# Experts' gate and up products with the weights as the stationary operand, and rooms by rank

**Profiler page.** One profiled execution on the slowest core, in us unless ns is written; L12 is line 12 of the kernel. 1 busy time (PEld: TensorE's weight loads), 2 busy tenths in 40 slices (PEclk: granted clock), 3 DMA queues, 4 the chain that ended last, 5 costly groups with the idle time before them and its releaser, 6 DMA issues.

```text
span 712.0 us, 11891 instructions
## 1 busy us (share of the span) xinstructions
PE 675.1 (95%) x4927; PEld 398.6 (56%) x4927; DVE 243.4 (34%) x524; ACT 149.8 (21%) x326; POOL 151.5 (21%) x183
## 2 busy tenths in 40 slices
PE   3899999999999999999879999999999999999985
PEld 3557546565447775544575546566546654665432
DVE  5310099900225873332475211110111011101196
ACT  6112100111156771121301111101101110111032
POOL 5127930900033631213010300000100010001500
PEclk9999999999999999999989999999999999999998
DMA  9994760608967003390693899979999999999713
GB/s 327 388 326 73 235 233 1 237 0 345 300 243 302 10 1 120 133 339 29 220 372 118 284 374 382 392 267 418 391 385 399 417 378 382 391 420 360 251 74 142
DMA packets 50855, 186.17 MB, mean 261 GB/s; under 512 B 7200, under 2 KB 9785, under 8 KB 46576
## 3 DMA queue, kind: packets, MB, share of 16 engines
q1 hardware_dynamic: 43568, 163.18, 61.1%
q0 software_dynamic: 7120, 22.17, 9.3%
q10 hardware_dynamic: 112, 0.04, 0.0%
HBM read 163.13 MB, written 22.31 MB: 260 GB/s over the span
## 4 chain that ended last, share of the span: by engine, by line
PE 88%; DMA 5%; DVE 3%; issue 1%; ACT 1%; SPq 0%; POOL 0%; DVEq 0%; ACTq 0%
PE bank L1871 12%; PE bank L1580 12%; PE bank L1878 10%; PE bank L1704 10%; PE bank L1903 5%; PE bank L1894 5%; PE bank L1643 5%; DMA slots<-in_w_ada 4%; PE bank L1585 4%; PE bank L1523 3%; PE bank L1886 3%; PE bank L1541 3%; PE bank L1738 2%; PE bank L1858 2%; PE bank L1911 2%; PE bank L2037 1%
## 5 line engine op out<-in xcount | busy, mean ns | idle before, releaser
L1580 PE MATMUL bank<-ra,slots 128*128 128x512 f32 x192 | 83.3, 594 | 0.4 <-DVE ra L918 0.4
L1871 PE MATMUL bank<-rb,rc 128*128 128x512 f32 x160 | 70.2, 595 | 0.0
L1704 PE MATMUL bank<-slots,rc 128*128 128x512 f32 x160 | 69.9, 593 | 0.0
L1254 DVE TENSOR_TENSOR rc<-re,bank 128x256 f32<-128x256 f32 (+1 forms) x32 | 10.2, 359 | 160.8 <-PE bank L1878 88.4
L1580 PEld LDWEIGHTS bank<-ra,slots 128*128 128x128 f32 x192 | 36.1, 190 | 45.6 <-issue 44.6
L1463 POOL COPY gi<-ridx 128x1 uint32<-128x1 uint32 x16 | 2.9, 184 | 248.7 <-PE bank L1858 223.3
L581 ACT ACTIVATE rb<-bank 128x512 f32<-128x512 f32 (+1 forms) x64 | 30.3, 524 | 109.5 <-PE bank L1580 49.7
L933 DVE SCALAR_TENSOR_TENSOR re<-re,cwT 128x670 f32<-128x670 f32 x60 | 52.3, 948 | 0.0
L1871 PEld LDWEIGHTS bank<-rb,rc 128*128 128x128 f32 x160 | 30.0, 190 | 37.3 <-issue 37.2
L1878 PE MATMUL bank<-slots,rc 128*64 128x256 f32 x448 | 50.6, 381 | 0.0
L1704 PEld LDWEIGHTS bank<-slots,rc 128*128 128x128 f32 x160 | 29.9, 190 | 34.9 <-issue 34.9
(11 more groups left out here) (322 smaller groups left out, 960.9 us busy)
## 6 DMA issues: line engine op xcount, KB each, us to landing
slots<-in_w_ada SPq DMA_DIRECT2D x10, 2048.0 KB, 12.6
slots<-in_moe_w_gate SPq DMA_DIRECT2D x8, 2048.0 KB, 12.5
rb<-in_moe_w_gate SPq DMA_DIRECT2D x8, 2048.0 KB, 11.8
slots<-in_moe_w_up SPq DMA_DIRECT2D x8, 2048.0 KB, 13.5
slots<-in_moe_w_down SPq DMA_DIRECT2D x8, 2048.0 KB, 13.8
rb<-in_moe_w_up SPq DMA_DIRECT2D x8, 2048.0 KB, 13.1
rb<-in_moe_w_down SPq DMA_DIRECT2D x8, 2048.0 KB, 11.3
scratch_yd<-rb SPq DMA_DIRECT2D x1, 7680.0 KB, 21.2
```

The costliest lines, as they stand in the source:

```text
L1580: ins = mm(b[:, :], w[:, k, m * P:(m + 1) * P], hT[:, k, 0:NLAT], start=k == 0, stop=k == KD - 1)
L1704: ins = mm(b[:, :], mT[:, k, i * P:(i + 1) * P], wo[k // 4][:, k % 4, 512 * hf:512 * hf + 512], start=k == 4, stop=k == 3)
L1871: ins = mm(bank[2 + q][:, :], rows[:, k, :], w[:, k, :], start=k == 0, stop=k == KD - 1)
```

**Old kernel.**

| of the profiled execution | |
|---|---|
| its own span | 712.0 us |
| median of the timed runs | 714.11 us |
| PE busy | 675.1 us (95%) |
| PE weight load busy | 398.6 us (56%) |
| DVE busy | 243.4 us (34%) |
| ACT busy | 149.8 us (21%) |
| chain that ended last | PE 88%, DMA 5%, DVE 3% |
| transfers | 186.17 MB, mean 261 GB/s |

**Computes.**

```python
D_MODEL = 1024
N_EXPERTS = 16
TOP_K = 2
D_FF = 512
...
    _, idx = lax.top_k(jnp.where(in_group, sel, -jnp.inf), TOP_K)
    wsel = jnp.take_along_axis(aff, idx, axis=-1)
    wsel = wsel / jnp.sum(wsel, axis=-1, keepdims=True)
    gate = jnp.sum(jax.nn.one_hot(idx, N_EXPERTS, dtype=jnp.float32) * wsel[..., None], axis=1)
    hid = jax.nn.silu(jnp.einsum('td,edf->tef', t, w_gate)) * jnp.einsum('td,edf->tef', t, w_up)
    y = jnp.einsum('tef,efd->td', hid * gate[:, :, None].astype(hid.dtype), w_down)
```

**Patch.** Gate and up are now computed turned: the weights are the stationary operand and the tokens move, as many columns as the room has rows. With a room of 128 or more a piece of weights is 128 columns wide; under 128 it is two pieces of 64 columns, in two column groups; at 64 or less four of 32. Each of the 16 experts takes 64 such pieces of 128 columns, in either form. The product of silu(gate) and up comes out with the hidden features on the partitions, so hid is written straight into hidT and is not turned. Gate now uses PSUM banks 2 and 3, up banks 6 and 7. The rooms become 128, 128, 160, 120, 108, 104, 96, 96, 80, 76, 72, 60, 56, 48, 44, 40. The down product keeps its three forms (128, 96 or 64 rows, by `held`); the room of rank 11, 96 before and 60 now, takes the form of 64. The second gate and up pass over the 32 "more" rows becomes part of the first.

```diff
-CAP = [P] * 6 + [96] * 6 + [64] * 4
+CAP = [P, P, P, 120, 108, 104, 96, 96, 80, 76, 72, 60, 56, 48, 44, 40]
...
+def held(c):
+
+    return P if c > 96 else 96 if c > 64 else 64
...
+    def halves(ap, n):
+
+        return ap[:, 0:2 * n].rearrange("p (f n) -> p f n", f=2)
...
             wide = turn(i, b) == WTILE
-            if wide:
+            n = c + EXTRA * wide
+            ge(act, "hid_done", i * 4 + (2 * b - 2))
+            for h in range(2):
+                act.wait_ge(S["gu_full"], i * 8 + (4 * b + h + 1))
+                if wide:
+                    sc.activation(gs2[:, 2 * h:2 * h + 2], halves(bank[2 + h], n)[:, :, P:n], ACT.Silu)
+                sc.activation(halves(gs[:, b, 2 * c * h:], c), halves(bank[2 + h], n)[:, :, 0:c],
+                              ACT.Silu).then_inc(S["silu_done"], 1)
+            xt_out(i + b, 1 - b)
+            if turn(i, b) == WTILE - 1:
                 act.wait_ge(S["more_xt"], 1)
-                sc.activation(xt2, bank[0][:, 0:256].rearrange("p (k n) -> p k n", k=KD), ACT.Copy).then_inc(S["more_xt_evac"], 1)
-            act.wait_ge(S["gu_full"], i * 4 + (2 * b + 1))
-            ge(act, "hid_done", i * 4 + (2 * b - 2))
-            w = 512 if c == P else 4 * c
-            sc.activation(gs[:, b, 0:w], bank[2][:, 0:w], ACT.Silu).then_inc(S["silu_done"], 1)
-            if wide:
-                sc.activation(gs2, bank[0][:, 0:P], ACT.Silu).then_inc(S["more_silu"], 1)
-            xt_out(i + b, 1 - b)
+                sc.activation(xt[:, 1 - b, :, P:P + EXTRA], bank[0][:, 0:256].rearrange("p (k n) -> p k n", k=KD),
+                              ACT.Copy).then_inc(S["more_xt_evac"], 1)
...
-            act.wait_ge(S["hidT_full"], i * 4 + (2 * b + 1))
-            ge(act, "y_full", i * 4 + (2 * b - 2))
-            w = 128 if c == 64 else 256
-            sc.activation(hidT[:, b, 0:w], bank[6][:, 0:w], ACT.Copy).then_inc(S["hidT_evac_a"], 1)
...
+        link(v.tensor_tensor(pairs, order.unsqueeze(2).to_broadcast([P, 14, 14]),
+                             K("iota")[:, 0:14].unsqueeze(1).to_broadcast([P, 14, 14]), ALU.is_equal))
+        link(v.tensor_tensor(pairs, pairs, K("caps").unsqueeze(1).to_broadcast([P, 14, 14]), ALU.mult))
+        link(v.tensor_reduce(capy[:, 2:NE], pairs, AX.X, ALU.add))
+        link(v.memset(capy[:, 0:2], float(P)))
...
-            dve.wait_ge(S["silu_done"], i * 2 + (b + 1))
-            dve.wait_ge(S["gu_full"], i * 4 + (2 * b + 2))
-            ge(dve, "hidT_full", i * 4 + (2 * b - 2))
-            for cols in {P: (slice(0, 256), slice(256, 512)), 96: (slice(0, 256), slice(256, 384)),
-                         64: (slice(0, 128), slice(128, 256))}[c]:
-                v.tensor_tensor(hid[:, b, cols], gs[:, b, cols], bank[3][:, cols], ALU.mult).then_inc(S["hid_done"], 1)
-            if turn(i, b) == WTILE:
-                dve.wait_ge(S["more_silu"], 1)
-                v.tensor_tensor(hid2, gs2, bank[1][:, 0:P], ALU.mult).then_inc(S["more_hid"], 1)
+            wide = turn(i, b) == WTILE
+            n = c + EXTRA * wide
+            ge(dve, "y_full", i * 4 + (2 * b - 2))
+            for h in range(2):
+                dve.wait_ge(S["silu_done"], i * 4 + (2 * b + h + 1))
+                dve.wait_ge(S["gu_full"], i * 8 + (4 * b + h + 3))
+                if wide:
+                    v.tensor_tensor(hidT2[:, 2 * h:2 * h + 2], gs2[:, 2 * h:2 * h + 2], halves(bank[6 + h], n)[:, :, P:n], ALU.mult)
+                v.tensor_tensor(hidT[:, b, 2 * h:2 * h + 2, 0:c], halves(gs[:, b, 2 * c * h:], c),
+                                halves(bank[6 + h], n)[:, :, 0:c], ALU.mult).then_inc(S["hid_done"], 1)
...
-            dve.wait_ge(S["hidT_full"], i * 4 + (2 * b + 2))
-            ge(dve, "y_full", i * 4 + (2 * b - 2))
-            a, w = {P: (256, 256), 96: (256, 128), 64: (128, 128)}[c]
-            v.tensor_copy(hidT[:, b, a:a + w], bank[7][:, 0:w]).then_inc(S["hidT_evac_d"], 1)
-            if turn(i, b) == WTILE:
-                v.tensor_copy(hidT2, bank[7][:, 256:384]).then_inc(S["more_hidT_evac"], 1)
...
+        def gate_up(q, w, rows, n):
+
+            parts = 1 if n >= P else 2 if n > 64 else 4
+            m = P // parts
+            for h in range(2):
+                for f in range(2):
+                    for k in range(KD):
+                        for a in range(parts):
+                            o = (2 * h + f) * P + a * m
+                            ins = mm(bank[q + h][a * m:a * m + m, f * n:f * n + n], w[:, k, o:o + m], rows[:, k, 0:n],
+                                     start=k == 0, stop=k == KD - 1)
+                ins.then_inc(S["gu_full"], 1)
+
...
+                    ins = mm(to[64 * h:64 * h + 64, 0:w], ht[:, f, 0:64], wd[:, f, 512 * h + a:512 * h + a + w],
+                             start=f == 0, stop=f == FC - 1)
...
+                    ins = mm(to[32 * h:32 * h + 32, 0:256], ht[:, f], wd[:, f, 256 * h:256 * h + 256],
...
+            n = c + EXTRA * wide
             w = weights(i, b, 0)
             pe.wait_ge(S["xt_evac_a"], i * 2 + (b + 1))
             pe.wait_ge(S["xt_evac_d"], i * 2 + (b + 1))
             if wide:
-                pe.wait_ge(S["more_in"], 16)
-                for q in range(KD):
-                    ins = nc.tensor.transpose(bank[0][:, EXTRA * q:EXTRA * q + EXTRA], xg2[:, q:D:KD],
-                                              ident[0:EXTRA, 0:EXTRA])
-                ins.then_inc(S["more_xt"], 1)
-            ge(pe, "hid_done", i * 4 + 2 * b)
-            if c == P:
-                ins = gate_up_rows(0, w, rows)
-                if wide:
-                    pe.wait_ge(S["more_xt_evac"], 1)
-                    ins = gate_up_more(0, w)
-                ins.then_inc(S["gu_full"], 1)
-                w = weights(i, b, 1)
-                ins = gate_up_rows(1, w, rows)
-                if wide:
-                    ins = gate_up_more(1, w)
-                ins.then_inc(S["gu_full"], 1)
-            elif c == 96:
-                gate_up_halves(0, w, rows)
-                gate_up_quarters(0, w, rows).then_inc(S["gu_full"], 1)
-                w = weights(i, b, 1)
-                gate_up_quarters(1, w, rows)
-                gate_up_halves(1, w, rows).then_inc(S["gu_full"], 1)
-            else:
-                gate_up_halves(0, w, rows).then_inc(S["gu_full"], 1)
-                w = weights(i, b, 1)
-                gate_up_halves(1, w, rows).then_inc(S["gu_full"], 1)
+                pe.wait_ge(S["more_xt_evac"], 1)
+            if turn(i, b) == WTILE + 1:
+                pe.wait_ge(S["more_y_evac"], 1)
+            gate_up(2, w, rows, n)
+            gate_up(6, weights(i, b, 1), rows, n)
             if turn(i, b) == 0:
                 table()
                 b_ = take("gateT")
                 pe.wait_ge(S["mod_ready"], 8)
                 give(nc.tensor.transpose(b_[0:16, 0:P], mod[:, 5, :, :].rearrange("p s k -> p (s k)"), ident))
-            if wide:
-                pe.wait_ge(S["more_silu"], 1)
             xT(i + b, 1 - b, 0)
...
-            ge(pe, "hidT_evac_a", i * 2 + b)
-            ge(pe, "hidT_evac_d", i * 2 + b)
-            for hf in range(2):
-                pe.wait_ge(S["hid_done"], i * 4 + (2 * b + hf + 1))
-                for n, f in enumerate({P: ((0, 1), (2, 3)), 96: ((0, 1), (2,)), 64: ((0,), (1,))}[c][hf]):
-                    ins = nc.tensor.transpose(bank[6 + hf][:, n * P:(n + 1) * P], hid[:, b, f * P:(f + 1) * P], ident)
-                if wide and hf == 1:
-                    pe.wait_ge(S["more_hid"], 1)
-                    ins = nc.tensor.transpose(bank[7][:, 256:384], hid2, ident)
-                ins.then_inc(S["hidT_full"], 1)
             xT(i + b, 1 - b, 1)
+            if turn(i, b) == WTILE - 1:
+                pe.wait_ge(S["xt_evac_a"], i * 2 + (b + 2))
+                pe.wait_ge(S["more_in"], 16)
+                for q in range(KD):
+                    ins = nc.tensor.transpose(bank[0][:, EXTRA * q:EXTRA * q + EXTRA], xg2[:, q:D:KD],
+                                              ident[0:EXTRA, 0:EXTRA])
+                ins.then_inc(S["more_xt"], 1)
             wd = weights(i, b, 2)
...
-            ht = hidT[:, b, :]
+            ht = hidT[:, b]
+
+            def later():
+                pe.wait_ge(S["hid_done"], i * 4 + (2 * b + 2))
+
             ge(pe, "y_evac_a", i * 2 + b)
             ge(pe, "y_evac_d", i * 2 + b)
-            pe.wait_ge(S["hidT_evac_a"], i * 2 + (b + 1))
-            if c == P:
-                down_rows(0, wd, ht, lambda: pe.wait_ge(S["hidT_evac_d"], i * 2 + (b + 1))).then_inc(S["y_full"], 1)
+            pe.wait_ge(S["hid_done"], i * 4 + (2 * b + 1))
+            if held(c) == P:
+                down_rows(0, wd, ht, later).then_inc(S["y_full"], 1)
                 if wide:
-                    pe.wait_ge(S["more_hidT_evac"], 1)
-                    down_more(wd).then_inc(S["more_y"], 1)
+                    down_quarters(bank[2], wd, hidT2).then_inc(S["more_y"], 1)
```

(80 more changed lines are left out.)

20 lines of the change are left out of this document (5 added, 15 removed).

**Predicted.** The prediction took TensorE to set the time in the experts' stage, with the transfers close behind. 714 less 26 saved plus 5 for transfers made 693, stated as 695 us with a little for imperfect quarters, range 682 to 728.

**Outcome.** Run time went up by 7.7%.

| | before | after |
|---|---|---|
| median of 5 runs each | 714.38 us | 768.81 us |
| lowest and highest | 713.57, 715.57 | 767.43, 772.74 |
| ratio, 95% interval | | 1.0767 (1.0741 to 1.0793) |
| span of the profiled execution | 712.0 us | 770.9 us |
| PE busy | 675.1 us | 672.0 us |

A forecast was written before the change was run, and what follows sets the result against it.

The forecast's parts named there:

- The step that failed: Experts' gate and up: the records' busy pace, 0.110 us per row of room plus overhead, was taken as the stage's time.
- The sum: Experts' gate and up: 156 us for 1,416 rows plus 12 us overhead, together 168 us against 182 before.
- Loads into different column groups: Weight loads in gate and up: two 64-column loads take 0.14 us together, so halves, probably quarters, follow the moving columns.
- My strongest way to the other side: Five smallest experts: 32-column records keep 0.029 us, 14.8 us each, about 40 us more, near 733 us; slower overall 0.25.
- The saving of TensorE's time: Experts' stage: 14 us less in gate and up, 10 in turns, 2 in rank 11's down product; 26 us.
- One reading: Weight load before the change: a 128-column load with 2 columns moving still takes about 0.11 us a record.
- The term for the transfers: Experts' weight transfers: small experts need about 18 us of transfer for 12 us of work, giving back 5 us.

**Why the prediction was wrong.**

**The main cause.** The change raises TensorE's matmul records from 4,927 to 8,124 (in gate and up of a small expert from 64 to 512, with a weight load each), and its instructions did not arrive in time. In the changed kernel TensorE stood still for 57.2 us inside gate and up and for 8.1 us behind the last down product, with nothing to wait for but its next instruction; the kernel before has 0.6 us of this. Inside a small expert the stops come after every 128 matmul records. These runs show what they are. Halving the records of the five smallest experts, with the same arithmetic, cut the stops inside gate and up to 16.3 us and the time from 768.8 to 723.6 us. Leaving out the overflow code, never executed here, and the branches past it removed the stop behind the last product, and the kernel took 762.0 us. Moving 32 KB instead of 2,048 KB per weight transfer, with the matmuls unchanged, cut the stops to 25.2 us and the time to 726.2 us; with both the halving and the light transfers no stop inside the tiles was left, at 694.8 us. So the stops are the supply of instructions, and the weights' transfers slow it: in the tile of 60 rows a lot of 128 records came every 5.7 to 7.3 us beside the weights' transfers and every 3.5 to 3.7 us without them. The narrow rooms use one up in 1.5 us (44 rows) to 1.9 us (60 rows) at the full clock. Where on the chip the two meet, no run shows.

The Trainium skill, page "Advanced Engine Details and Errata", section "ISA Cache", gives a cache line of 16 KB or 256 instructions. The traces agree: 128 matmuls and 128 weight loads are 256 instructions, and the instruction queue moved 27 packets and 0.44 MB more than before, 16 KB each.

**The second cost, the clock.** Behind the longer stops TensorE works at 1.2 GHz: after a stop of 5.4 us the granted clock was 0.50 in a stretch of the tile with 60 rows, and after one of 5.6 us a lot of the tile with 44 rows took 2.57 us instead of 1.46. With light transfers, where the stops of the 60-row tile were 1.6 to 1.9 us, it stayed at 1.00. The sum by the profiled spans: 712.0, less 25 saved, plus 64.7 more of stops, is 752; the span was 770.9. The 19 us left are what I put down to the slower clock. It was not measured by itself, but TensorE's busy time agrees in size: the same instructions kept it busy for 672.0 us at a mean clock of 0.936 and, with light transfers, for 658.9 us at 0.963.

**The step that failed.** The sum took the busy pace of the records as the time of the stage: 16 experts at a pace that follows the moved columns, plus 0.006 us of overhead for each of 2,048 steps. I asked only what a record costs once it is there (weight load, columns), never whether the engine would be fed. The count of records per expert, 64 before in a small room and 512 after, stood in the diff. The densest rows that I had from the kernel before, 0.029 us a record, stood in runs of only 128 in these tiles, so they could show no stop. What the runs put in place of that free supply is 65.3 us of stops and, by difference, 19 us of lower clock.

**What held.** Loads into different column groups do run side by side, also in quarters: at full clock 128 records of 32 columns with 44 moving took 1.46 us, 0.0114 us each, far under the 0.029 us of the longer moves before. My strongest way to the other side (the narrow records keep their 0.029 us, 733 us in all) therefore did not happen in the pieces of 32 columns; the loss came from elsewhere and was larger. In pieces of 64 columns it does hold: below 72 rows they stayed at 0.030 us a record. The Trainium skill, page "TensorEngine Tiling (Array Packing)", section "Key Properties", says that different tiles of the array can load weights and multiply in parallel, and the trace agrees, with these 0.0114 us. The saving of TensorE's time, 26 us by my sum, was right in size: with light transfers the kernel before took 714.56 us and the changed one, with 64-column pieces in its five smallest rooms, 694.81, with 2.2 and 7.0 us of stops behind the last product; without those the difference is 24.6 us. Its gate and up took 169.5 us, where my sum had 168: the five smallest took 7 us more than the sum had for 32-column pieces, the others 6 us less. One reading was a little off: the rows of the 128-column load with 2 columns moving divide to 0.12 us a record, not 0.11, which changes nothing in the sum.

**The term for the transfers was mis-sized.** For what the transfers would take back of the gain I took 5 us, from 18 us of transfer for a small expert; that figure had no working, and at the 376 to 411 GB/s of the full stretches an expert's weights take 15.3 to 16.7 us. With the old form kept for rooms of 128 rows and more and of 64, and the new one for eight rooms between, no long stop is left, yet the kernel took 711.3 us beside 713.5; with light transfers it took 688.5. So of 26 us that this version saves with light transfers, 24 are gone with full ones in the old order of the tiles. 3.2 of them are short stops for instructions, 7.0 are waits for weights, some 5 are a longer wait for VectorE behind the last store, and 7 are more busy time at a lower mean clock (658.8 us at 0.980, against 651.8 at 0.991). Without its stops this version would still be near 708 us; so I hold, though no run shows it, that even a perfect supply of instructions would not have given the changed kernel 693 us in this order. With the tiles in another order, so that buffers come free sooner, it took 703.5 us, 1.4% faster than the kernel before.

**What to carry to other kernels.**

Count the instructions of a rewritten product as well as its columns: where a lot of 256 is used up sooner than the next one comes (here mostly 5.4 to 7.3 us beside the weights' transfers), the engine stands still, and behind the stops of 5.4 and 5.6 us it worked at the lower clock. Code that is skipped can cost too: here 8.1 us, with the branches past it. And where the transfers run at a share near 1.0, a faster engine gains only what the order of the work lets the transfers move earlier.

**What was not expected of the hardware.**

- TensorE's instructions came in lots of 128 matmuls and 128 loads, every 3.5 to 4.0 us with the data queues nearly idle, mostly every 5.4 to 7.3 us beside the weight transfers. Why the first is not shorter stays open.
- Skipping the overflow tiles' code, which was not executed, cost 8.1 us at the end of the changed kernel. In the five runs with this longer code the stop was 5.0 to 8.2 us; in five with the shorter code of before, 0.3 to 3.2 us. That points to the length, but shrinking one room alone took it from 0.6 to 3.2 us, so more than the length counts, and what stays open.
- 128 records with 32 columns loaded and 44 moved took 1.46 us, so two records with their loads can start within 0.023 us. With 64 columns loaded the pace stopped at 0.030 us a record from 60 moved columns down to 40. Which part of the engine sets that floor, no run shows.
